# Where the squares of a normalisation are added: TensorE instead of VectorE, in a decoder block on eight cores

### What is the reference?

```python
mod = silu(c) @ w_ada + b_ada
shift1, scale1, gate1, shift2, scale2, gate2 = split(mod, 6)
h = x * rsqrt(mean(x * x, axis=-1) + EPS) * norm1_g * (1 + scale1) + shift1
proj = h @ w_in
...
x = x + gate1 * (merged @ w_out)
h2 = rms_norm(x, norm2_g) * (1 + scale2) + shift2
x = x + gate2 * (square(relu(h2 @ w_mlp1 + b_mlp1)) @ w_mlp2 + b_mlp2)
```

### Which lines change?

VectorE no longer adds the pairs, and no longer waits for ScalarE's squares. TensorE sums all eight chunks, waiting for the even ones by ScalarE's count and for the odd ones by VectorE's. The copy of the core's own columns of `xT` moves from VectorE to ScalarE, behind its squares and ahead of the root.

```diff
@@ scalar
             for j in range(4):
                 act.wait_ge(x_loaded[j], 16)
                 a(x_sq[:, 2 * j], xT[:, 2 * j], ACT.Square).then_inc(xsq_ready, 1)
+            a(x_own[:], xT[:, :, O0:T], ACT.Copy).then_inc(xown_ready, 1)
             act.wait_ge(x_summed, 1)
@@ vector
             for j in range(4):
                 dve.wait_ge(x_loaded[j], 16)
-                step(v.tensor_tensor(x_sq[:, 2 * j + 1], xT[:, 2 * j + 1], xT[:, 2 * j + 1], ALU.mult))
-                dve.wait_ge(xsq_ready, j + 1)
-                v.tensor_tensor(x_sq[:, 2 * j], x_sq[:, 2 * j], x_sq[:, 2 * j + 1], ALU.add).then_inc(xpair_ready, 1)
-            v.tensor_copy(x_own[:], xT[:, :, O0:T]).then_inc(xown_ready, 1)
+                v.tensor_tensor(x_sq[:, 2 * j + 1], xT[:, 2 * j + 1], xT[:, 2 * j + 1], ALU.mult).then_inc(xodd_ready, 1)
@@ tensor
             for j in range(4):
-                pe.wait_ge(xpair_ready, j + 1)
-                for b in range(TB):
-                    for r in range(0, P, 32):
-                        last = mm(bank[0][r:r + 32, b:b + 1], x_sq[:, 2 * j, b * P + r:b * P + r + 32], ones[:, 0:1],
-                                  j == 0 and b == 0, j == 3 and b == TB - 1)
+                for i, ready in enumerate((xsq_ready, xodd_ready)):
+                    pe.wait_ge(ready, j + 1)
+                    for b in range(TB):
+                        for r in range(0, P, 32):
+                            last = mm(bank[0][r:r + 32, b:b + 1], x_sq[:, 2 * j + i, b * P + r:b * P + r + 32], ones[:, 0:1],
+                                      j == 0 and i == 0 and b == 0, j == 3 and i == 1 and b == TB - 1)
             last.then_inc(x_summed, 1)
```

More of the change, by code:

```diff
@@ L203, in hybrid_block @@
         c_spread, c_sigged, c_ready = sem("c_spread"), sem("c_sigged"), sem("c_ready")
-        xsq_ready, xpair_ready, x_summed, x_rooted, xown_ready = sem("xsq_ready"), sem("xpair_ready"), sem("x_summed"), sem("x_rooted"), sem("xown_ready")
+        xsq_ready, xodd_ready, x_summed, x_rooted, xown_ready = sem("xsq_ready"), sem("xodd_ready"), sem("x_summed"), sem("x_rooted"), sem("xown_ready")
         x_inverse, x_spread, k_inverse, k_spread, ki_inverse, ki_spread = (
```

### What did one profiled run look like?

One profiled execution on the slowest core, in us unless ns is written; L12 is line 12 of the kernel. 1 busy time (PEld: TensorE's weight loads), 2 busy tenths in 40 slices (PEclk: granted clock), 3 DMA queues, 4 the chain that ended last, 5 costly groups with the idle time before them and its releaser, 6 DMA issues.

```text
span 299.3 us, 3687 instructions; the slowest of 8 cores (286.6 to 299.3 us)
## 1 busy us (share of the span) xinstructions
PE 270.4 (90%) x1486; PEld 165.6 (55%) x1486; DVE 170.2 (57%) x323; ACT 80.7 (27%) x154; POOL 1.7 (1%) x10
## 2 busy tenths in 40 slices
PE   4339987899999999999999999999965999999995
PEld 1227665687788877888647954353424233333334
DVE  0889999857999988999615984801013011110014
ACT  2535524466247323200322003750021000000200
POOL 1000000000000000000000000000000000000000
PEclk9999999999979888888888888888885688999999
DMA  6999999999999999999199999999999999999931
GB/s 183 300 313 326 373 319 341 348 342 287 351 342 335 348 340 345 335 338 319 43 316 323 344 337 357 343 327 336 347 344 338 347 337 333 344 345 331 302 118 37
DMA packets 14851, 93.05 MB, mean 311 GB/s; under 512 B 1649, under 2 KB 2417, under 8 KB 4594
## 3 DMA queue, kind: packets, MB, share of 16 engines
q1 hardware_dynamic: 14546, 92.69, 92.3%
q10 hardware_dynamic: 288, 0.13, 0.2%
HBM read 92.55 MB, written 0.26 MB: 310 GB/s over the span
## 4 chain that ended last, share of the span: by engine, by line
PE 75%; DVE 13%; DMA 6%; ACT 3%; SPq 1%; issue 1%; DVEq 0%
PE bank L736 72%; DVE ring L492 6%; DMA ring<-in_units 6%; DVE xT L541 2%; DVE h_lo L549 2%; ACT h_hi L338 1%; PE bank L1034 1%; PE bank L993 1%; PE bank L899 1%; SPq L284 1%; SPq L269 1%; DVE w_lo L526 0%; DVE sc L537 0%; DVE y L731 0%; ACT w_hi L327 0%
## 5 line engine op out<-in xcount | busy, mean ns | idle before, releaser
L492 DVE CUSTOM_DVE_ANT_0 ring<-ring,c_act,col 128x1024 f32<-128x1024 f32 x48 | 59.3, 1278 | 0.5 <-DMA ring<-in_units 0.4
L736 PE MATMUL bank<-h_hi,w_hi 128*128 128x512 f32 x72 | 31.1, 432 | 8.2 <-DVE h_lo L549 8.2
L736 PE MATMUL bank<-ring,h 128*64 128x512 f32 x128 | 33.2, 679 | 3.2 <-DVE h L703 3.2
L736 PE MATMUL bank<-ring,h_own 128*64 128x512 f32 (+2 forms) x160 | 31.1, 518 | 0.0
L710 DVE TENSOR_TENSOR u_in<-bank,col 128x512 f32<-128x512 f32 x4 | 2.8, 692 | 48.3 <-PE bank L1034 48.3
L736 PE MATMUL bank<-ring,uT 128*64 128x512 f32 (+1 forms) x176 | 30.1, 495 | 0.0
L736 PE MATMUL bank<-h_hi,w_lo 128*128 128x512 f32 x72 | 29.6, 411 | 0.0
L736 PE MATMUL bank<-h_lo,w_hi 128*128 128x512 f32 x72 | 29.6, 411 | 0.0
L736 PE MATMUL bank<-w_hi,h_hi 128*128 128x512 f32 x64 | 28.5, 445 | 0.0
L736 PE MATMUL bank<-w_hi,h_lo 128*128 128x512 f32 x64 | 27.4, 428 | 0.0
L736 PE MATMUL bank<-w_lo,h_hi 128*128 128x512 f32 x64 | 27.4, 428 | 0.0
(11 more groups left out here) (213 smaller groups left out, 331.7 us busy)
## 6 DMA issues: line engine op xcount, KB each, us to landing
ring<-in_units SPq DMA_DIRECT2D x80, 1024.0 KB, 16.9
ring<-in_units SPq DMA_DIRECT2D x4, 836.0 KB, 18.1
xT<-in_xt SPq DMA_DIRECT2D x4, 512.0 KB, 7.6
ring<-in_units SPq DMA_DIRECT2D x8, 256.0 KB, 21.4
ring<-in_units SPq DMA_DIRECT2D x1, 768.0 KB, 12.1
out<-y SPq DMA_DIRECT2D x2, 64.0 KB, 1.7
out<-y ACTq DMA_DIRECT2D x2, 64.0 KB, 1.6
col<-in_cols SPq DMA_DIRECT2D x1, 124.5 KB, 5.2
```

What stands on the lines that cost most here:

```text
L492: v.tensor_tensor_reduce(out=w, in0=w, in1=c_act[:], scale=1.0, scalar=col[:, V_BADA + f:V_BADA + f + 1], op0=ALU.mult, op1=ALU.add, accum ...
L736: return nc.tensor.matmul(out_, lhsT, rhs, start=start, stop=stop, skip_group_check=True)
```

### What were the times without the change?

| What | Value |
|---|---|
| Time, median of 2 runs | 303.6 us (303.23 to 303.97) |
| Profiled execution: its time | 301.71 us |
| Profiled execution: span of its slowest core (3) | 299.3 us |
| Spans of the eight cores | 286.6 to 299.3 us |
| TensorE busy (core 3) | 270.4 us, 90% |
| VectorE busy | 170.2 us, 57% |
| ScalarE busy | 80.7 us, 27% |
| Transfers | 93.05 MB, mean 311 GB/s |
| Chain that ended last, by engine | TensorE 75%, VectorE 13%, DMA 6%, ScalarE 3% |

### What was expected?

The prediction took loads to bound the kernel ahead of 22 us: the sum's 0.4 us gain would be added to idling, so the terms on the path sum to 0, giving 303.5 us, range 301.5 to 305.2.

### Did it help?

New time over old: 1.0116, so slower.

The changed kernel took 306.99 us (median of 11 runs, 305.76 to 307.57); the kernel before, run beside it, 303.89 us (10 runs). The ratio is 1.0116, with a 95% interval of 1.0074 to 1.0157: slower, by some 3 us, where no change was forecast.

What follows compares the result with a forecast made beforehand.

Steps and rivals of the forecast that it cites:

- loads bound the kernel ahead of 22 us: Before VectorE's second weight unit: its gate opens at 22.10 us on a transfer, after 0.38 us of idling.
- ScalarE's copy fits into its wait for the sum: On ScalarE before the root: the added copy, sized like a 0.63 us square, ends near 14.1 us, inside that wait.
- eight groups of sums: On TensorE: back to back at 0.60 us each, 4.8 us, sum ready near 15.6 us instead of 16.04, 0.4 us earlier.
- the sums may start at 10.71 us: On TensorE: the first group of sums may start when ScalarE's first square is done, at 10.71 us.
- The way to the other side: On TensorE: sums at twice the group time, 9.6 us, end 4.3 us later, use 0.4 us of slack, giving 307.5 us.
- the second weight reduction could begin some 0.4 us later at no cost: On VectorE at 22.10 us: the reduction waits for its load, leaving 0.4 us of slack against a later sum.

### Why was the prediction wrong?

The main cause, shown by runs: the change adds 64 small matmuls, which the profile shows as 128 records, to the start of TensorE's stream, and TensorE ran out of loaded instructions. After record 216 of 256 it stood still for 6.10 us, until a 16 KB block of instructions had come through DMA engines that were full of weights. The first weight reduction on VectorE began 4.32 us later, the second 3.85 us later, and the kernel took 306.99 us where it had taken 303.89, a ratio of 1.0116 (1.0074 to 1.0157). The profile names no releaser for the stop; that it is the instructions follows from the stop's fixed place in the stream, from the packets and from the runs told here.

Point by point:

- That loads bound the kernel ahead of 22 us, so that nothing is gained by a quicker sum of the squares: this held. With two of the four pairs added on VectorE again, TensorE had 192 records, did not stop, had the sum at 14.9 us, and the kernel took 290.99 us beside 291.39 (ratio 0.9992, 0.9968 to 1.0016): the earlier sum was waited out at loads.
- That ScalarE's copy fits into its wait for the sum: this held (0.61 us, done at 13.3 us in the changed kernel).
- That eight groups of sums, one for each chunk, take 8 x 0.60 = 4.8 us, so that the sum is ready near 15.6 us and the path gets no longer: this is the step that failed. It priced the matmuls by their busy time and took the instructions as always there. The busy part was even shorter, 216 records in 3.06 us, some 0.45 us a group; but with the stop of 6.10 us the sum was done only at 20.35 us, and the root, which follows it, began at 20.42 us. With 64 matmuls of ones (128 records) put ahead of the sums of the kernel before, and nothing else, the stop came after the same 216 records, for 5.15 us, and the ratio was 1.0155 (1.0089 to 1.0221) beside 1.0106 (1.0062 to 1.0151) for the change itself on the same chip.
- That the sums may start at 10.71 us, when ScalarE's first square is done: that time is the start of the VectorE addition that waited for this square. The first product of the changed kernel began at 10.47 us, so little hangs on it.
- The way to the other side that the prediction named, sums at twice their group time, would have delayed the path by some 4 us, to 307.5 us. The delay has that size, but its cause is another: no group ran slower. That 307.5 lies near the measured time is luck.
- That the second weight reduction could begin some 0.4 us later at no cost was sized well: 4.32 us of delay at the first became 3.85 us at the second, and that stood unchanged at 61 us, where TensorE takes over the path.

Not tried was a version that sums all eight chunks on TensorE and has the block fetched earlier.

### What carries over to other kernels?

Moving a few microseconds of work to an idle engine as very many small instructions can cost more than its busy time: here 216 matmul records, one every 14 ns, used up the loaded instructions faster than the next 16 KB came through full DMA queues. Before such a move, count the instructions in the dense stretch, look in the trace for the packets of the instruction queue, and ask whether the engine has idle time between the stretch's start and their arrival. In a timeline, idle time with the releaser "issue" between two like instructions of one group, followed by a resumption 2.2 to 3.0 us after the start of such a packet, was the mark of it here.

### What did the runs show of the hardware?

- The wait for a 16 KB block of instructions hangs on what the DMA engines carry: the stop was 1.16 to 1.72 us on the eight cores with the weight loads held back, and 3.73 to 6.37 us on those of the changed kernel with them running.
- What the loads delay is the packet's start: 1.8 to 1.9 us after the first record of the sums with the loads held, 5.0 to 7.1 us in the changed kernel. From the packet's start to TensorE's going on it was 2.3 to 2.9 us with the loads held and 2.2 to 3.0 us in the changed kernel.
- TensorE stopped behind the same 216 records, 432 instructions, whether all of them summed squares or 128 of them were padding, and did not stop with 192.
- The same 64 small matmuls of 32 columns took 1.89 us when their outputs went round four 32-row parts of a bank, and 6.93 us (127 of 128 records) when all went to one part.
